# Convolution state and last rows of a gated MLP: 88-column transposes in place of 16- and 10-column ones, and spare products in five widths

## The chip, the cores and the metric

The kernel runs on one core of one Trainium2 chip. The metric is the device time of one execution in microseconds (us); the figure given is the median of several runs. Engines: TensorE (PE), its weight loads (PEld), VectorE (DVE), ScalarE (ACT), GpSimd (POOL) and SyncE (SP, which issues most transfers). TensorE's clock is granted at one of two levels, 1.2 or 2.4 GHz.

## What is computed

One decoder layer for a prompt of 512 tokens and 8 sample tokens, each sample with 4096 cached keys: a gated linear recurrence beside latent attention, an output projection, and an MLP with a width-3 causal convolution between its up-projection and its gate. The change is in the MLP. In the reference:

```
def causal_dwconv(x, buf, w, b):
    k = w.shape[0]
    s = x.shape[1]
    xx = jnp.concatenate([buf.astype(x.dtype), x], axis=1)
    out = b + xx[:, 0:s] * w[0]
    for j in range(1, k):
        out = out + xx[:, j:j + s] * w[j]
    return out, xx[:, xx.shape[1] - (k - 1):]
...
    h2 = rms_norm(x, lp['norm2_g']) * (1.0 + scale2) + shift2
    up, ffn_buf_new = causal_dwconv(h2 @ lp['w_up'], ffn_buf, lp['ffn_conv_w'], lp['ffn_conv_b'])
    val, gt = jnp.split(up, 2, axis=-1)
    x = x + gate2 * ((jax.nn.gelu(gt) * val) @ lp['w_down'])
```

`ffn_buf` is the convolution state, for each of the 8 samples the last two rows of 5632 channels (zeros for the prompt). Outputs are the layer's rows and the new states, among them `ffn_buf_new`: the last two rows of the prompt and, for each sample, its old second row and its new row.

## The kernel before

Activations lie with channels on the 128 partitions and the 520 tokens (512 of the prompt, 8 samples) along the free dimension. Every large product is made in float32 out of three products of rounded halves (`three`: high x high, high x low, low x high), each in two column halves of 260. TensorE's instructions are written out by hand in order, as are those of every other engine; semaphores join them. Four PSUM buffers of two banks are handed out in a fixed rotation: `job(n)` numbers the jobs, `claim` makes TensorE wait until the buffer's last job was read, `full` and `free_value` tell of a job that was written and read.

**Up-projection.** After the output projection TensorE sums the squares of the second norm (`J_N2`). ScalarE forms the root, VectorE scales each of 8 blocks of normed rows (L2379), ScalarE rounds it (L1813), VectorE subtracts for the low half (L2384). The up-products of 44 channel blocks follow (22 values, 22 gates): in the first lap block k waits for its split rows, later ones for weights rounded by ScalarE (L1798) and subtracted by VectorE (L2363). ScalarE copies each product out (`evacuate`, L1821); GpSimd keeps the last two prompt columns and the 8 sample columns of each block in `UT` (L904, 128 x 10); VectorE runs the convolution, in which the samples read the state from `FS`.

**The state's turn (job `J_FST`).** SP loads the state into `fs_tok` (L754), 16 rows (sample, row) of 5632 channels on 16 partitions. TensorE, between the norm's sum and the first up-product, runs 4 spare products of 128 x 256 float32 (`keep_busy`, L923, two records each), waits for the load, and turns the state with 44 transposes of 16 x 128, one for each channel block (the transposes' helper is L912). VectorE copies the result into `FS` (L2400) after the last split of normed rows.

**Down-projection.** Eight output blocks of 22 steps; for block m+2, ScalarE rounds and VectorE subtracts weights while block m+1 runs (`down_high`, `down_low`), and SP loads them (L774). After blocks 1, 3 and 5 TensorE turns the last rows: 16, 16 and 12 transposes of `UT[:, channel block, :]` (128 x 10) into two PSUM buffers (`J_FT`). ScalarE copies them into `ft_tok` (10 partitions, L1863) after its share of the weights for blocks 3, 5 and 7, and SP stores them in six pieces (`last_rows`, L766 and L767). In block 7, `first_columns` turns the finished output rows for the prompt (`J_Y`), and a short tail turns the last columns and the samples (`J_YL`, `J_YS`).

Of the kernel before, what the change touches and what calls it, by code (L numbers as in the profile page):

```python
# [28 lines left out]
ACT = mybir.ActivationFunctionType  # L29
# [3 lines left out]
P = 128  # L33
D = 1024
KT = D // P
NP, NS = 512, 8
# [154 lines left out]
def job(n):  # L191

    return n % 4 + 4 * (USED[n % 4] + n // 4)
# [66 lines left out]
J_WO = [job(n) for n in (0, 1, 2, 11, 4, 5, 6, 8)]  # L260
J_N2, J_FST = job(9), job(10)
UP0 = KT + 4
J_DOWN = [job(UP0 + 2 * FT + 4 * (m // 2) + m % 2) for m in range(KT)]
J_FT = [job(UP0 + 2 * FT + 4 * (n // 2) + 2 + n % 2) for n in range(6)]
Y0 = UP0 + 2 * FT + 4 * ((KT - 1) // 2)
J_Y = [job(Y0 + n) for n in (2, 3, 6, 7)]
J_YL, J_YS = job(Y0 + 4), job(Y0 + 10)


def up_job(n):  # L270
# [4 lines left out]
def build(nc, t):  # L275
    with ExitStack() as ctx:
        def sb(name, shape, dt=F32):
            return ctx.enter_context(nc.sbuf_tensor(name, shape, dt))
# [25 lines left out]
        page_of = sb("page_of", [P, NS], I32)  # L304
        row_of = sb("row_of", [P, NS], I32)
        half_of = sb("half_of", [P, 2, NS], I32)
        UT = sb("UT", [P, 2 * FT, 10])
        FS = sb("FS", [P, 2 * FT, 2 * NS])
        rw_at = -(-nc.sbuf_base // 32) * 32
        RW = sb("RW", [P, 12288])  # L310
# [55 lines left out]
        newrow = new_all[0:1, :].rearrange("p (s d) -> p s d", s=NS)  # L366

        fs_free = FS[:, :, :].rearrange("p m n -> p (m n)")
        ut_free = UT[:, :, :].rearrange("p m n -> p (m n)")
        GROUP = 32  # L370
        KWW = 4 * NOPE + 4
        latH = nc.alloc_sbuf_tensor_at("latents_high", [P, 3, 4 * P], FR, offset=rb_at + 4 * 2096)
# [73 lines left out]
        UU = [RW[:, 8192 + 2 * UW * e:8192 + 2 * UW * (e + 1)].rearrange("p (g n) -> p g n", g=2) for e in range(2)]  # L446
        CV = [RW[:, 8192 + 4 * UW + T * g:8192 + 4 * UW + T * (g + 1)] for g in range(2)]
        GE = RW[:, 8192 + 4 * UW + 2 * T:8192 + 4 * UW + 3 * T]
        fs_tok = RB[0:2 * NS, 0:2 * FF]
        y_tok = [RB[:, D * n:D * n + D] for n in range(5)]  # L450
        y_last = RB[:, 0:4 * D].rearrange("p (n d) -> p n d", n=4)[:, :, D - P:D]
        ft_tok = sq[0:10, :, :].rearrange("p k n -> p (k n)")[:, 1536:1536 + 2 * D]
        assert 2 * FT * P <= KT * T + 1536

        def ft_width(n):

            return min(D, 2 * FF - D * n)


        ps = [ctx.enter_context(nc.psum_tensor(f"ps{i}", [P, 2, 512], F32)) for i in range(4)]  # L460
# [6 lines left out]
        def flat(j):  # L467
            return ps[j % 4][:, :, :].rearrange("p a b -> p (a b)")
# [129 lines left out]
        def claim(eng, j, lap=0):  # L598
            if j // 4 >= 1 or not isinstance(lap, int):
                eng.wait_ge(psum_free[j % 4], j // 4 + lap)  # L600

        def free_value(j, lap=0):
            return j // 4 + 1 + lap
# [42 lines left out]
        def _(sp):  # L646
# [104 lines left out]
            for m in range(2):  # L751
                up_weights(m, bass.ds(P * m, P))
            full(sp, J_WO[KT - 1])
            sp.dma_start(fs_tok, t["state_ffn_conv"].rearrange("l b r w -> (l b r) w")).then_inc(s_fst, 16)  # L754
            wd = t["w_down"].rearrange("l (k p) n -> p (l k) n", p=P)
            with sp.Fori(1, FT // 2) as i:
                for e in range(2):
                    sp.wait_ge(s_wlo, 4 * i + 2 * e - 2)
                    up_weights(e, bass.ds(2 * P * i + P * e, P))

            def last_rows(r):

                for j in J_FT[2 * r:2 * r + 2]:
                    sp.wait_ge(psum_free[j % 4], free_value(j))
                c, w = 2 * D * r, min(2 * D, 2 * FF - 2 * D * r)
                sp.dma_start(t["o_ffn_conv_p"][0, 0, :, c:c + w], ft_tok[0:2, 0:w]).then_inc(s_kept, 16)  # L766
                sp.dma_start(t["o_ffn_conv_s"][0, :, 1, c:c + w], ft_tok[2:10, 0:w]).then_inc(s_kept, 16)  # L767

            for m in range(KT):
                if m == 1:  # L770
                    full(sp, up_job(2 * FT - 1))
                else:
                    sp.wait_ge(s_wlo, 2 * FT + 3 * max(m - 1, 0))
                sp.dma_start(wdn[:, m % 2, :, :], wd[:, :, P * m:P * m + P]).then_inc(s_wdn[m % 2], 16)  # L774
                if m == 5:
                    last_rows(0)
            last_rows(1)
            last_rows(2)
            for n in range(4):
                sp.wait_ge(psum_free[J_Y[n] % 4], free_value(J_Y[n]))  # L780
                sp.dma_start(t["o_y_p"][0, P * n:P * n + P, 0:D - P], y_tok[n][:, 0:D - P]).then_inc(s_out, 16)
# [1 line left out]
            sp.dma_start(t["o_y_p"].rearrange("b (n p) d -> p (b n) d", p=P)[:, :, D - P:D], y_last).then_inc(s_out, 16)  # L783
            sp.wait_ge(psum_free[J_YS % 4], free_value(J_YS))
            sp.dma_start(t["o_y_s"].rearrange("b s d -> (b s) d"), y_tok[4][0:NS, :]).then_inc(s_out, 16)
            sp.wait_ge(s_kept, 16 * 6)
            sp.wait_ge(s_out, 16 * 16)


# [1 line left out]
        def _(pool):  # L791
# [108 lines left out]
            with pool.Fori(0, FT // 2) as i:  # L900
                for e in range(2):
                    for g in range(2):
                        pool.wait_ge(psum_free[(up_job(2 * e + g)) % 4], free_value(up_job(2 * e + g), i))
                        nc.gpsimd.tensor_copy(UT[:, bass.ds(FT * g + 2 * i + e, 1), :], UU[e][:, g, NP:UW]).then_inc(s_ut, 1)  # L904


        @block.tensor
        def _(pe):
            mm = nc.tensor.matmul

            def tr(out, in_, n):
                return nc.tensor.transpose(out, in_, ident[0:n, 0:n])  # L912
# [7 lines left out]
            def keep_busy(scratch, n):  # L920

                for _ in range(n):
                    mm(scratch, ones, cst[:, 0:2 * P], start=True, stop=True)  # L923
# [479 lines left out]

            j = J_FST
            claim(pe, j)
            keep_busy(flat(j)[:, 768:1024], 4)
            pe.wait_ge(s_fst, 16)
            for m in range(2 * FT):
                last = tr(flat(j)[:, 2 * NS * m:2 * NS * m + 2 * NS], fs_tok[:, P * m:P * m + P], 2 * NS)
            last.then_inc(psum_full[j % 4], 1)  # L1410

            def up_products(e, g, k):
# [41 lines left out]
            for m in range(KT):  # L1454
                j = J_DOWN[m]
                claim(pe, j)
                for k in range(FT):
                    for n, (a, b) in enumerate(PIECES):
                        if k == a:
                            pe.wait_ge(s_wlo, 2 * FT + 3 * m + n + 1)  # L1460
                    if m == 0 and k in (0, FT - 2, FT - 1):
                        pe.wait_ge(s_hid, max(k + 1, FT - 2))
                    if m == KT - 1 and k in (4, 14):
                        first_columns(k // 14 * 2)
                    last = three(j, wdH[m % 2], wdL[m % 2], k, actH, actL, k, k == 0, k == FT - 1)
                last.then_inc(psum_full[j % 4], 1)
                if m % 2 == 1 and m < KT - 1:

                    pe.wait_ge(s_ut, 2 * FT)
                    for n in (m - 1, m):  # L1470
                        j = J_FT[n]
                        claim(pe, j)
                        for c in range(0, ft_width(n), P):
                            last = tr(flat(j)[0:10, c:c + P], UT[:, KT * n + c // P, :], P)
                        last.then_inc(psum_full[j % 4], 1)

            claim(pe, J_YS)
            for k in range(KT - 1):
# [10 lines left out]
        def _(act):  # L1489
# [364 lines left out]
            mlp(FT // 2 - 1, 1, 0)  # L1854
            for m in range(1, KT):
                down_high(m)
                if m >= 3 and m % 2 == 1:
                    if m > 3:
                        act.wait_ge(s_kept, 16 * (m - 3))
                    for n in (m - 3, m - 2):  # L1860
                        j, w = J_FT[n], ft_width(n)
                        full(act, j)
                        A(ft_tok[:, D * (n % 2):D * (n % 2) + w], flat(j)[0:10, 0:w], ACT.Copy).then_inc(psum_free[j % 4], 1)  # L1863
            for n in (1, 3):
                j = J_Y[n]
                full(act, j)
# [6 lines left out]
        def _(dve):  # L1873
# [523 lines left out]
                    scaled(k + 2)  # L2397

            full(dve, J_FST)
            V.tensor_copy(FS[:, :, :].rearrange("p m n -> p (m n)"), flat(J_FST)[:, 0:4 * FT * NS]).then_inc(psum_free[J_FST % 4], 1)  # L2400
            dve.wait_ge(psum_free[J_FST % 4], free_value(J_FST))
            for e in range(2):
                V.memset(UU[e][:, :, 0:2], 0.0).then_inc(s_pads, 1)
# [91 lines left out]
```

## Time and profile before

| | us |
|---|---|
| median of 3 runs | 964.74 |
| lowest and highest run | 963.88, 965.33 |
| span of the profiled execution | 963.0 |
| TensorE busy in the span | 932.5 |
| VectorE busy | 648.3 |
| ScalarE busy | 527.2 |
| GpSimd busy | 190.4 |

The span runs from the first to the last instruction of one profiled execution. Busy times are sums over stages with different limits. The chain that ended last is followed back from the last instruction to what released each step; work on it sets the time, work beside it does not. A mean length of one TensorE instruction is longer than its pace, since they overlap; the pace is read from the chain.

### The profile page before, as it was taken

What the parts mean: (1) busy time and instruction counts of PE and PEld (TensorE: products, weight loads), DVE (VectorE), ACT (ScalarE), POOL (GpSimd) and SP (SyncE); (2) the same over time, 40 slices, a digit from 0 to 9 for tenths busy, and PEclk for the clock granted to TensorE, in tenths of its full rate; (3) what the DMA queues carried; (4) which work ended last, traced back from release to release, by engine and by line L of the source; (5) the groups of instructions that cost most, each with busy time, mean ns of one, the idle gap of its engine ahead of it and who ended that gap; (6) DMA issues with size and microseconds to landing.
All of it is one profiled execution on the core that took longest, in us unless ns stands there. A gap on an engine that the chain in (4) does not pass through costs nothing.

```text
span 963.0 us, 20520 instructions
## 1 busy us (share of the span) xinstructions
PE 932.5 (97%) x7954; PEld 872.2 (91%) x7954; DVE 648.3 (67%) x1241; ACT 527.2 (55%) x1188; POOL 190.4 (20%) x191
## 2 busy tenths in 40 slices
PE   5899999999999999999999999999999999999998
PEld 3588876799999999999899989999999999999997
DVE  2893378588798987988873667777777777713221
ACT  2414845798989889898872344444444443312111
POOL 0031223323433334333440210010000011000000
PEclk9999999999999999999999999999999999999999
DMA  9986633300221202202121433333333332652202
GB/s 336 325 271 221 219 132 106 138 2 24 88 92 42 88 24 97 102 24 89 45 67 45 110 59 89 88 87 87 95 99 100 97 87 60 171 134 61 65 3 90
DMA packets 106819, 100.16 MB, mean 104 GB/s; under 512 B 7135, under 2 KB 95471, under 8 KB 104654
## 3 DMA queue, kind: packets, MB, share of 16 engines
q1 hardware_dynamic: 102950, 77.91, 27.7%
q0 software_dynamic: 3456, 20.97, 6.1%
q8 instruction: 50, 0.82, 0.3%
q10 hardware_dynamic: 340, 0.27, 0.1%
q14 instruction: 23, 0.19, 0.1%
HBM read 96.41 MB, written 2.94 MB: 103 GB/s over the span
## 4 chain that ended last, share of the span: by engine, by line
PE 88%; DVE 4%; ACT 3%; DMA 2%; issue 1%; SPq 0%; POOL 0%; DVEq 0%; ACTq 0%; POOLq 0%
PE ps L917 51%; PE ps L1303 19%; PE ps L912 7%; DMA RW<-w_ada 2%; PE ps L950 2%; PE ps L1210 2%; PE ps L1261 2%; PE ps L1298 1%; PE ps L1089 1%; PE ps L923 1%; PE ps L1236 1%; DVE input_low L1940 1%; ACT qrot L1725 0%; DVE up_weights_low L2363 0%; DVE RB L2379 0%
## 5 line engine op out<-in xcount | busy, mean ns | idle before, releaser
L917 PE MATMUL ps<-normed_high,up_weights_high 128*128 128x260 f32 x704 | 142.5, 284 | 0.1
L917 PE MATMUL ps<-normed_high,up_weights_low 128*128 128x260 f32 x704 | 142.5, 284 | 0.0
L917 PE MATMUL ps<-normed_low,up_weights_high 128*128 128x260 f32 x704 | 142.2, 284 | 0.0
L855 POOL TENSOR_TENSOR latents_low<-RB,latents_high 128x512 fp32r<-128x512 f32 (+1 forms) x72 | 86.2, 1197 | 168.8 <-ACT latents_high L1682 160.3
L1303 PE MATMUL ps<-key_weights_high,latents_high 128*128 128x260 f32 x528 | 116.4, 302 | 0.8 <-ACT RB L1729 0.7
L1798 ACT ACTIVATE up_weights_high<-RW 128x1024 fp32r<-128x1024 f32 x44 | 46.5, 1060 | 128.0 <-PE ps L917 128.0
L917 PEld LDWEIGHTS ps<-normed_high,up_weights_high 128*128 128x128 f32 x704 | 108.9, 189 | 0.6 <-DVE normed_low L2384 0.6
L917 PEld LDWEIGHTS ps<-normed_high,up_weights_low 128*128 128x128 f32 x704 | 109.2, 190 | 0.0
L917 PEld LDWEIGHTS ps<-normed_low,up_weights_high 128*128 128x128 f32 x704 | 108.7, 189 | 0.0
L1303 PE MATMUL ps<-key_weights_high,latents_low 128*128 128x260 f32 x528 | 106.3, 283 | 0.0
L1303 PE MATMUL ps<-key_weights_low,latents_high 128*128 128x260 f32 x528 | 106.2, 282 | 0.0
L1303 PEld LDWEIGHTS ps<-key_weights_high,latents_high 128*128 128x128 f32 x528 | 81.3, 189 | 3.5 <-issue 1.4
L1303 PEld LDWEIGHTS ps<-key_weights_high,latents_low 128*128 128x128 f32 x528 | 81.5, 189 | 0.0
L1303 PEld LDWEIGHTS ps<-key_weights_low,latents_high 128*128 128x128 f32 x528 | 81.0, 188 | 0.0
L2363 DVE TENSOR_TENSOR up_weights_low<-RW,up_weights_high 128x1024 fp32r<-128x1024 f32 x44 | 54.9, 1250 | 33.5 <-ACT up_weights_high L1798 29.0
L904 POOL COPY UT<-RW 128x10 f32 x44 | 24.7, 560 | 243.6 <-ACT RW L1821 243.6
L917 PE MATMUL ps<-hidden_high,down_weights_high 128*128 128x260 f32 x352 | 71.5, 284 | 1.3 <-issue 1.3
L2277 DVE TENSOR_REDUCE FS<-kvT 128x8 f32<-128x512 f32 x88 | 59.7, 679 | 18.3 <-ACT kvT L1725 18.3
L917 PE MATMUL ps<-hidden_high,down_weights_low 128*128 128x260 f32 x352 | 70.8, 282 | 0.0
L917 PE MATMUL ps<-hidden_low,down_weights_high 128*128 128x260 f32 x352 | 70.7, 282 | 0.0
L2277 DVE TENSOR_REDUCE FS<-krT 128x8 f32<-128x512 f32 x88 | 59.7, 678 | 16.0 <-ACT krT L1725 15.5
L2277 DVE TENSOR_REDUCE FS<-qrot 128x8 f32<-128x512 f32 x88 | 59.7, 678 | 5.4 <-ACT qrot L1725 5.4
(335 smaller groups left out, 2107.0 us busy)
## 6 DMA issues: line engine op xcount, KB each, us to landing
RW<-w_ada SPq DMA_DIRECT2D x24, 1024.0 KB, 7.5
RW<-w_up SPq DMA_DIRECT2D x44, 512.0 KB, 5.0
RW<-w_down SPq DMA_DIRECT2D x8, 1408.0 KB, 7.1
RW<-w_in SPq DMA_DIRECT2D x11, 512.0 KB, 6.6
RB<-w_o SPq DMA_DIRECT2D x8, 512.0 KB, 4.3
RB<-x_prompt SPq DMA_DIRECT2D x2, 1024.0 KB, 13.2
o_y_p<-RB SPq DMA_DIRECT2D x4, 448.0 KB
cst<-consts SPq DMA_DIRECT2D x1, 845.0 KB, 12.6
```

The lines of the kernel that those rows point to most:

```text
L855: nc.gpsimd.tensor_tensor(latL[:, g % 3, c:4 * P], turned[:, g % 3, c:4 * P], latH[:, g % 3, c:4 * P].bitcast(F32), ALU.subtract).then_inc ...
L904: nc.gpsimd.tensor_copy(UT[:, bass.ds(FT * g + 2 * i + e, 1), :], UU[e][:, g, NP:UW]).then_inc(s_ut, 1)
L912: return nc.tensor.transpose(out, in_, ident[0:n, 0:n])
L917: last = mm(ps[j % 4][rows[0]:rows[1], h, 0:H], lhsT, src[:, h * H:(h + 1) * H], start=start, stop=stop)
L923: mm(scratch, ones, cst[:, 0:2 * P], start=True, stop=True)
L950: last = mm(flat(j)[32 * g:32 * g + 32, 0:256], cT[:, k, :], ring[:, q if n < 2 else q % 2, kk, 256 * g:256 * g + 256], start=(k == 0), st ...
L1210: last = mm(bank(name)[:, at:at + w], headq[0:QK, P * n:P * n + P], headk[0:QK, 0:w], start=True, stop=True)
L1261: last = mm(bank("pv")[r:r + GROUP, 0:KV], snd_all[e][:, HEADS * n:HEADS * n + GROUP], lat[e][:, n, :], start=(n < 4), stop=(n >= KTILES - 4))
L1303: last = mm(kslot(j)[:, h, 0:KWW], a[:, g % 3, at:at + P], b[:, e, h, :], start=(i == 0), stop=(i == 2))
L1798: A(wuH[:, KT * g:KT * g + KT, :], wup[:, c, KT * g:KT * g + KT, :], ACT.Copy).then_inc(s_whi, 1)
L2277: V.tensor_reduce(ssd[e][:, HEADS * c:HEADS * c + HEADS], sqd[c % 3].rearrange("p (m d) -> p m d", d=NOPE), AX.X, ADD).then_inc(s_sqr, 1)
L2363: V.tensor_tensor(wuL[:, KT * g:KT * g + KT, :], wup[:, c, KT * g:KT * g + KT, :], wuH[:, KT * g:KT * g + KT, :].bitcast(F32), SUB).then_i ...
```

## The change

The state is loaded as 88 rows (row of the state, channel block) by 8 samples of 128 channels, so that each of 8 transposes turns one sample's two rows in all 44 channel blocks: 88 x 128 into 128 x 88. The results lie in two PSUM banks, four samples in each, and VectorE copies them to `FS`, whose layout stays, in two copies. In place of the 4 spare products stand 15, three each of 512, 256, 288, 260 and 128 columns, with rounded up-weights as both operands, behind a wait for ScalarE's first rounding of up-weights.

`UT` is stored token by token (10 x 44 instead of 44 x 10), so GpSimd's copies write with a stride of 44, and two tokens by 44 channel blocks are one operand of 128 x 88. Five transposes after product block 1 turn all last rows into 88 partitions by 5 x 128 in one PSUM buffer; one copy of ScalarE and three stores of SP replace six of each. The jobs of the down-projection are numbered anew, so that the product blocks go round all four buffers.

```
-J_DOWN = [job(UP0 + 2 * FT + 4 * (m // 2) + m % 2) for m in range(KT)]
-J_FT = [job(UP0 + 2 * FT + 4 * (n // 2) + 2 + n % 2) for n in range(6)]
-Y0 = UP0 + 2 * FT + 4 * ((KT - 1) // 2)
-J_Y = [job(Y0 + n) for n in (2, 3, 6, 7)]
-J_YL, J_YS = job(Y0 + 4), job(Y0 + 10)
+DOWN0 = UP0 + 2 * FT
+J_FT = job(DOWN0 + 2)
+J_DOWN = [job(DOWN0 + m + (m >= 2)) for m in range(KT)]
+J_Y = [job(DOWN0 + KT + n) for n in (1, 2, 3, 5)]
+J_YL, J_YS = job(DOWN0 + KT + 4), job(DOWN0 + KT + 6)
...
-        UT = sb("UT", [P, 2 * FT, 10])
+        UT = sb("UT", [P, 10, 2 * FT])
...
-        fs_tok = RB[0:2 * NS, 0:2 * FF]
+        fs_tok = RB[0:4 * FT, 0:NS * P].rearrange("p (b c) -> p b c", b=NS)
...
-            sp.dma_start(fs_tok, t["state_ffn_conv"].rearrange("l b r w -> (l b r) w")).then_inc(s_fst, 16)
+            sp.dma_start(fs_tok, t["state_ffn_conv"].rearrange("l b r (m c) -> (l r m) b c", c=P)).then_inc(s_fst, 16)
...
+            def last_rows():
+
+                sp.wait_ge(psum_free[J_FT % 4], free_value(J_FT))
+                sp.dma_start(t["o_ffn_conv_p"].rearrange("l b r (m c) -> (l b r m) c", c=P), ft_tok[:, 0:P]).then_inc(s_kept, 16)
+                for i in range(2):
+                    sp.dma_start(t["o_ffn_conv_s"][0, i:NS:2, 1, :].rearrange("q (m c) -> m q c", c=P),
+                                 ft_tok[2 * FT * i:2 * FT * (i + 1), P:5 * P].rearrange("p (q c) -> p q c", q=4)).then_inc(s_kept, 16)
...
-                        nc.gpsimd.tensor_copy(UT[:, bass.ds(FT * g + 2 * i + e, 1), :], UU[e][:, g, NP:UW]).then_inc(s_ut, 1)
+                        nc.gpsimd.tensor_copy(UT[:, :, bass.ds(FT * g + 2 * i + e, 1)], UU[e][:, g, NP:UW].unsqueeze(2)).then_inc(s_ut, 1)
...
             claim(pe, j)
-            keep_busy(flat(j)[:, 768:1024], 4)
+            pe.wait_ge(s_whi, 1)
+            for n in (512, 256, 288, 260, 128):
+                for _ in range(3):
+                    mm(flat(j)[:, 512:512 + n], wuH[:, 5, :], wuH[:, 0:4, :].rearrange("p k n -> p (k n)")[:, 0:n], start=True, stop=True)
             pe.wait_ge(s_fst, 16)
-            for m in range(2 * FT):
-                last = tr(flat(j)[:, 2 * NS * m:2 * NS * m + 2 * NS], fs_tok[:, P * m:P * m + P], 2 * NS)
+            for b in range(NS):
+                c = 512 * (b // 4) + 4 * FT * (b % 4)
+                last = tr(flat(j)[:, c:c + 4 * FT], fs_tok[:, b, :], 4 * FT)
             last.then_inc(psum_full[j % 4], 1)
...
-                if m % 2 == 1 and m < KT - 1:
-
+                if m == 1:
                     pe.wait_ge(s_ut, 2 * FT)
-                    for n in (m - 1, m):
-                        j = J_FT[n]
-                        claim(pe, j)
-                        for c in range(0, ft_width(n), P):
-                            last = tr(flat(j)[0:10, c:c + P], UT[:, KT * n + c // P, :], P)
-                        last.then_inc(psum_full[j % 4], 1)
+                    claim(pe, J_FT)
+                    for q in range(5):
+                        last = tr(flat(J_FT)[0:4 * FT, P * q:P * q + P], UT[:, 2 * q:2 * q + 2, :].rearrange("p i m -> p (i m)"), P)
+                    last.then_inc(psum_full[J_FT % 4], 1)
...
-                if m >= 3 and m % 2 == 1:
-                    if m > 3:
-                        act.wait_ge(s_kept, 16 * (m - 3))
-                    for n in (m - 3, m - 2):
-                        j, w = J_FT[n], ft_width(n)
-                        full(act, j)
-                        A(ft_tok[:, D * (n % 2):D * (n % 2) + w], flat(j)[0:10, 0:w], ACT.Copy).then_inc(psum_free[j % 4], 1)
+                if m == 3:
+                    full(act, J_FT)
+                    A(ft_tok, flat(J_FT)[0:4 * FT, 0:5 * P], ACT.Copy).then_inc(psum_free[J_FT % 4], 1)
...
-            V.tensor_copy(FS[:, :, :].rearrange("p m n -> p (m n)"), flat(J_FST)[:, 0:4 * FT * NS]).then_inc(psum_free[J_FST % 4], 1)
+            for h in range(2):
+                ins = V.tensor_copy(FS[:, :, NS * h:NS * h + NS].rearrange("p m n -> p n m"),
+                                    ps[J_FST % 4][:, h, 0:2 * FT * NS].rearrange("p (n m) -> p n m", n=NS))
+                st.did(ins) if h == 0 else ins.then_inc(psum_free[J_FST % 4], 1)
```

## Rows read from the trace of the kernel before

**Rows 1.** The page: share of the span by engine in the chain.

```profile
PE 88%; DVE 4%; ACT 3%; DMA 2%; issue 1%; SPq 0%; POOL 0%; DVEq 0%; ACTq 0%; POOLq 0%
```

**Rows 2.** Chain in order of time, from 565 us: start us, us, engine, tile, line.

```profile
565.49 0.66 DVE RB L2379
566.15 0.67 DVE normed_low L2384
...
566.87 253.77 PE ps L917 x2100
...
853.91 1.75 PE ps L912 x16
855.66 31.73 PE ps L917 x264
...
920.86 1.31 PE ps L912 x12
...
940.92 1.53 PE ps L912 x14
...
956.98 0.02 issue
```

**Rows 3.** TensorE's groups by form: count | busy us, mean ns | idle before.

```profile
L917 PE MATMUL ps<-hidden_high,down_weights_high 128*128 128x260 f32 x352 | 71.5, 284 | 1.3 <-issue 1.3
L912 PE MATMUL ps<-cst,RB 16*128 16x16 f32 x44 | 2.9, 208 | 0.6 <-DMA RB<-state_ffn_conv 0.6
```

**Rows 4.** Timeline of TensorE, 556.5 to 577 us: start, us, line, operation.

```profile
559.22 1.89 PE L923 MATMUL ps<-cst 128*128 128x256 f32 x8
561.74 2.88 PE L912 MATMUL ps<-cst,RB 16*128 16x16 f32 x44 [0.62 <-DMA RB<-state_ffn_conv]
564.55 0.51 PE L917 MATMUL ps<-normed_high,up_weights_high 128*128 128x260 f32 x2
...
567.47 0.64 PE L917 MATMUL ps<-normed_low,up_weights_high 128*128 128x260 f32 x2
567.90 0.64 PE L917 MATMUL ps<-normed_high,up_weights_low 128*128 128x260 f32 x2
...
569.58 0.45 PE L917 MATMUL ps<-normed_high,up_weights_high 128*128 128x260 f32 x2
```

**Rows 5.** Stretches: length, busy us of PE PEld DVE ACT POOL, granted clock, DMA.

```profile
561.00:566.00 5.00, 4.37 (x54) 4.03 (x54) 4.86 (x11) 2.17 (x3) 0.00 (x0) 1.00 0.79 183
566.10:569.40 3.30, 3.25 (x15) 2.95 (x14) 3.30 (x7) 2.01 (x3) 0.00 (x0) 0.50 0.00 0
569.60:575.00 5.40, 5.40 (x47) 5.40 (x46) 4.15 (x8) 1.51 (x3) 0.00 (x0) 1.00 0.00 0
```

**Rows 6.** Timelines of VectorE and ScalarE, 556 to 580 us.

```profile
563.42 0.74 DVE L2384 SCALAR_TENSOR_TENSOR normed_low<-RB,modT,normed_high 128x512 fp32r<-128x512 f32 x1
...
572.92 0.89 DVE L2400 COPY FS<-ps 128x704 f32<-128x704 f32 x1
...
575.91 0.59 ACT L1821 ACTIVATE RW<-ps 128x520 f32<-128x520 f32 x1
```

**Rows 7.** Transfers: KB each and median landing; then landing times of the up-weights.

```profile
RB<-state_ffn_conv SPq DMA_DIRECT2D x1, 352.0 KB, 5.4
RW<-w_down SPq DMA_DIRECT2D x8, 1408.0 KB, 7.1
...
DMA to landing us min/median/max: 3.8/5.0/7.4
```

**Rows 8.** The page: GpSimd's copies of the last rows.

```profile
L904 POOL COPY UT<-RW 128x10 f32 x44 | 24.7, 560 | 243.6 <-ACT RW L1821 243.6
```

**Rows 9.** Timelines of SyncE and ScalarE in the down-projection, 850 to 880 us.

```profile
858.91 2.56 SPq L766 DMA_DIRECT2D o_ffn_conv_p<-sq  x1
...
876.05 0.40 SPq L774 DMA_DIRECT2D RW<-w_down  x1
...
871.62 2.75 ACT L1831 ACTIVATE down_weights_high<-RW 128x384 fp32r<-128x384 f32 x3 [13.06 <-PE ps L917]
```

More of the change, by code:

```diff
@@ L368, in build @@
         fs_free = FS[:, :, :].rearrange("p m n -> p (m n)")
-        ut_free = UT[:, :, :].rearrange("p m n -> p (m n)")
+        ut_free = UT[:, :, :].rearrange("p n m -> p (n m)")
         GROUP = 32
@@ L448, in build @@
         GE = RW[:, 8192 + 4 * UW + 2 * T:8192 + 4 * UW + 3 * T]
-        fs_tok = RB[0:2 * NS, 0:2 * FF]
+        fs_tok = RB[0:4 * FT, 0:NS * P].rearrange("p (b c) -> p b c", b=NS)
         y_tok = [RB[:, D * n:D * n + D] for n in range(5)]
         y_last = RB[:, 0:4 * D].rearrange("p (n d) -> p n d", n=4)[:, :, D - P:D]
-        ft_tok = sq[0:10, :, :].rearrange("p k n -> p (k n)")[:, 1536:1536 + 2 * D]
+        ft_tok = sq[0:4 * FT, :, :].rearrange("p k n -> p (k n)")[:, 1536:1536 + 5 * P]
         assert 2 * FT * P <= KT * T + 1536
-        def ft_width(n):
-            return min(D, 2 * FF - D * n)
         ps = [ctx.enter_context(nc.psum_tensor(f"ps{i}", [P, 2, 512], F32)) for i in range(4)]
@@ L759, in _ @@
                     up_weights(e, bass.ds(2 * P * i + P * e, P))
[L761 to L767, printed above, removed]
+            def last_rows():
[4 more added lines that the diff above has]
+                                 ft_tok[2 * FT * i:2 * FT * (i + 1), P:5 * P].rearrange("p (q c) -> p q c", q=4)).then_inc(s_kept, 16)
             for m in range(KT):
@@ L775, in _ @@
                 if m == 5:
-                    last_rows(0)
-            last_rows(1)
-            last_rows(2)
+                    last_rows()
             for n in range(4):
@@ L785, in _ @@
             sp.dma_start(t["o_y_s"].rearrange("b s d -> (b s) d"), y_tok[4][0:NS, :]).then_inc(s_out, 16)
-            sp.wait_ge(s_kept, 16 * 6)
+            sp.wait_ge(s_kept, 16 * 3)
             sp.wait_ge(s_out, 16 * 16)
```

## The prediction

> **What bounds the kernel now.** I read the chain that ended last first. TensorE carries 88% of it [rows 1]. Followed in order of time, the chain enters TensorE's products of the up-projection at 566.87 us, stays there for 253.77 us on end, and then goes through product blocks and turns of the down-projection, all on TensorE, until 956.98 us [rows 2]. The reader is to see two things in it. First, the turns of the last rows stand inside the down-projection as pieces of the chain of their own: two of 16 transposes, 1.75 us each (one is shown), and one of 12, 1.31 us. No engine waits for their result there, but each delays the products behind it. Second, ahead of 566.87 the chain runs through ScalarE and VectorE (root of the norm, then scaling and splitting the normed rows), so TensorE's work on the convolution state between 559 and 564.5 us is beside the path. Next I read the same groups by their form for the price of one [rows 3], then the engines and TensorE's clock around the state [rows 4 to 6], then queues and covers [rows 7 to 9]. The profiled execution has a span of 963.0 us; the median of the runs is 964.74, so 1.7 us lie outside the span. I take differences from the span and put them on the median.
>
> **Last rows, turned in 5 instead of 44.** A transpose here has the rows as its weights and streams the 128 columns of the identity; the new ones have 88 columns of weights where the old had 10, and stream the same 128. In the chain 44 old ones take 1.75 + 1.75 + 1.31 = 4.81 us, 0.109 each [rows 2]. The turns of the output have the widest weights, 128 x 128: 14 in 1.53 us [rows 2], again 0.109 each. So the width of the weights has no price in the chain, and nothing is left over per block. Five cost 0.55 us. Removed: 4.81 - 0.55 = **4.26 us**, all of it on the path. The new block stands after the second product block, where the first old one stood, and by then all last rows are kept: the last of them was copied while the first product block still ran, since GpSimd follows the up-products by one copy of about half a microsecond [rows 8].
>
> What follows the turn is off the path. ScalarE has one copy of 88 x 640 instead of six of up to 10 x 1024 and waits 13 us per block there [rows 9]. SP has three stores instead of six. The first of those issues took 2.56 us from 858.91, and the next weight load behind them was only issued at 876.05, when its buffer came free [rows 9]; three issues at 2.56 each would end near 867 and still hide. Weight loads land 7.1 us after issue [rows 7], and each is wanted a product block (15.9 us [rows 2]) later. The new numbering of the PSUM buffers gives every product block a buffer last used at least as long ago as before. At the end the second pair of output turns takes a buffer that the first pair (940.92 in the chain [rows 2]) filled, as before, and ten of the block's 22 steps lie between, time for a copy out. Nothing is gained or lost there.
>
> **The state, turned in 8 instead of 44, behind 15 spare products.** Before: 8 records of spare products 559.22 to 561.11, a wait to 561.74 for the state's load, 44 turns until 564.55 [rows 4]. After: the spare products have 3 x (512 + 256 + 288 + 260 + 128) = 4332 columns. The trace has no such product outside the split-weight work. At the pace of the down-products (264 of 260 columns in 31.73 us [rows 2, 3], so 0.12 each) they take 2.0 us; at the pace of the old spare products (8 of 256 columns in 1.89 us) 4.0 us. I take 2.0, since their operands are the rounded weights of the up-products; end 561.2, at worst 563.2. Eight turns cost between 0.06 (the 16-column ones, 2.9 us for 44 [rows 3]) and 0.11 each, so 0.5 to 0.9 us: they end between 562.2 and 564.1. The first normed row block is split at 564.16 (563.42 + 0.74) [rows 6], so either way the up-products now start at 564.2 instead of 564.55. That 0.35 us is worth nothing: the third block's products wait for VectorE again until 566.87 [rows 2], and VectorE hands over one block every 1.33 us (0.66 to scale, 0.67 to split [rows 2, 6]). I count **0**. If the turns were late, the six products of a block take 0.72 us of each 1.33, so TensorE could start as late as 566.6 and still meet the fifth block on time.
>
> The new wait, for the up-weights' first rounded half, is met before it is reached: ScalarE rounds that half between the squares whose sum TensorE takes just before. Behind it stand the state's turns and all up-products, but it ends first.
>
> The state's load changes from 16 pieces of 22 KB to 704 of 512 bytes. It landed 5.4 us after issue; the up-weight loads, also in 512-byte pieces and half as large again, land after 3.8 to 7.4, median 5.0 [rows 7]. I take 5.0 and keep 7.4: landing at 561.3 to 563.7, turns done by 564.6, inside the slack above. The two weight loads issued behind it are wanted after 575.91 [rows 6].
>
> The Trainium skill speaks against this edit: its page "DMA: Bandwidth & Descriptors", section "Why a DMA increments its semaphore by 16 and not by 1", has a copy run on the largest number of engines up to 16 that divides the slowest dimension, which is 16 for 16 partitions and 11 for 88. By it an engine would carry 64 pieces, as many as in an up-weight load, so the sum would stay 0; no run so far shows it.
>
> VectorE copies the turned state once (0.89 us); now twice, half each, writing with a stride. I bound the pair by 0.9 and 1.8 us (each as dear as the whole). It ends at 573.81; what stands behind it on VectorE (two small clears) is wanted by ScalarE only when it empties the first up-product at 575.91 [rows 6], 2.1 us later: 0 either way. GpSimd's 44 copies of the last rows write with a stride; one takes 0.56 us and the engine is idle 5.5 us before each (243.6 / 44) [rows 8], so even five times the price hides.
>
> **TensorE's clock** is the open term. It fell to 1.2 GHz (granted 0.50) after 566.0 and was back at 2.4 GHz after 569.5 [rows 5]. Before it fell the engine was recorded busy 4.4 of 5 us, but 2.9 of that were 16-column turns [rows 4, 5]. The fall cost almost nothing: the fifth block is ready at 566.82 + 2 x 1.33 = 569.48 [rows 2] and its products began at 569.58 [rows 4]. In the new kernel the engine idles for up to 2 us before 564.2 and then does the same products with gaps; I expect the same fall in the same place, worth -0.1 to 0.1.
>
> [...]
>
> **Sum.** -4.26 + 0: 958.7 us of span, 964.74 - 4.26 = **960.5 us**.
>
> **Rivals.**
> *The clock falls later* (chance 0.12). The slow stretch is 3.5 us long. Should it begin at the fifth block or later, where TensorE is the bound, pairs go every 0.43 (567.47 to 567.90 [rows 4]) instead of 0.24 us and about 3.5 x (1 - 0.24 / 0.43) = 1.5 us are lost: 962.0. For it: the gaps until 569.5 are there in both kernels. Against: in the trace the clock was down during the gaps and back when they ended.
> *The saving does not arrive* (0.04): the weights of the next block bind the down-projection once the turns are gone, and the time stays at 964.7. Against it: ScalarE waits 13 us per block for TensorE there [rows 9].
> *The state lands late, slower* (0.03). The up-products wait behind the turns. Up to a landing near 565.7 all is hidden; from there each microsecond costs one. It decides against the change 4.3 + 1.9 us later, at 572 us or 15.7 us after issue. At 18 us after issue the time would be 960.5 + (574.3 - 565.7) = 969. For it: 704 pieces instead of 16, on a queue that nothing passes. Against it: no up-weight load, with 1024 such pieces, took over 7.4.
>
> **Numbers.** Forecast 0.81, rivals 0.12, 0.04 and 0.03. The three runs before spread by 0.9 below and 0.6 above their median, and the front may give or take some tenths: the forecast's own range is 959.3 to 961.4. With the clock's rival the range is 959.3 to 962.3; what lies outside is about two in ten. A change under 0.2% (1.9 us) could not be told from none by such runs. Faster holds the forecast and the clock's rival, less the part of it in which two slow stretches come: 0.92; same 0.05; slower 0.03.
>
> **What would show it.** Right: one piece of 5 turns near 853.9 in the chain, about 0.55 us, product blocks of 15.9 us otherwise unbroken, up-products from about 564.2, chain entering TensorE for good near 566.9. Wrong: turns well over 0.11 us each, an idle gap of TensorE after 570 us, the granted clock at 0.50 after 569.5, or state turns starting after 565.

## The result and the profile after

The changed kernel takes 958.93 us (median of 4 runs, 957.92 to 959.91) beside 964.31 us for the kernel before (4 runs, 963.54 to 965.33: the three on record before the prediction and a fourth). The ratio is 0.9943, 95% interval 0.9929 to 0.9957. The forecast was a gain of 4.26 us; 5.38 were measured, and 958.93 lies 0.4 below the low end of the range. The profiled execution has a span of 956.9 us, 6.1 less than before.

The chain of waits after, in order of time (start us, us, engine, tile, line), answers [rows 2]:

```profile
555.29 1.11 PE ps L911 x4
...
567.70 251.12 PE ps L911 x2088
818.82 1.31 issue
820.13 31.97 PE ps L911 x264
852.10 0.55 PE ps L906 x5
852.64 82.22 PE ps L911 x684
...
952.32 0.75 PE ps L906 x5
```

Three rows of the chain before that [rows 2] doesn't hold, for comparison:

```profile
557.12 1.11 PE ps L917 x4
...
820.64 1.31 issue
...
958.40 0.75 PE ps L912 x5
```

Read three distances. From the first sum of the second norm (555.29) to the end of the up-products (818.82) are 263.53 us; the chain before had 557.12 to 820.64, which is 263.52. So in this pair the state's part of the change is worth nothing, in either direction. From the first down-product (820.13) to the last turns (952.32) are 132.19 us; before, 821.95 to 958.40, 136.45. The difference is 4.26 us: one piece of 5 turns in 0.55 us stands where 44 took 4.81, and nothing else in the down-projection moved. The rest, 557.12 - 555.29 = 1.83 us, lies ahead of the norm, where both kernels issue the same instructions. Of 6.1 us, 4.26 are the change and 1.83 are not.

TensorE's timeline from 557 us (start, us, line, operation, in brackets the idle time before and what ended it) answers [rows 4]:

```profile
557.21 2.43 PE L1403 MATMUL ps<-up_weights_high 128*128 128x512 f32 x15
559.75 0.82 PE L906 MATMUL ps<-cst,RB 88*128 88x88 f32 x8
562.49 0.48 PE L911 MATMUL ps<-normed_high,up_weights_high 128*128 128x260 f32 x2 [1.92 <-DVE normed_low L2375]
...
567.70 0.51 PE L911 MATMUL ps<-normed_high,up_weights_high 128*128 128x260 f32 x2 [0.34 <-DVE normed_low L2375]
```

A stretch of after, with the columns of [rows 5] (length, busy us and count of PE, PEld, DVE, ACT, POOL, granted clock, DMA share, GB/s):

```profile
561.00:566.00 5.00, 2.90 (x18) 2.34 (x18) 4.96 (x10) 2.48 (x4) 0.00 (x0) 1.00 0.20 48
```

The turns end at 560.6, then TensorE idles for 1.92 us until VectorE hands over the first normed block, and then waits some 0.3 us for each further block until 567.70. VectorE paces this stretch before and after. In this execution the clock did not fall here: the granted clock is 1.00 from 561 until 575 us too, where the kernel before had 0.50 from 566.1 to 569.4 [rows 5].

Then the covers of the edits. VectorE's timeline after, with the two copies to FS and what it idles for behind them, answers [rows 6]:

```profile
571.09 1.39 DVE L2392 COPY FS<-ps 128x352 f32<-128x352 f32 x2
...
574.21 1.22 DVE L2354 TENSOR_TENSOR up_weights_low<-RW,up_weights_high 128x1024 fp32r<-128x1024 f32 x1 [1.58 <-ACT up_weights_high L1793]
```

ScalarE's timeline, with the one copy of the last rows and the rounding of the next block's weights, answers [rows 9]:

```profile
854.84 0.68 ACT L1854 ACTIVATE sq<-ps 88x640 f32<-88x640 f32 x1
868.62 2.74 ACT L1826 ACTIVATE down_weights_high<-RW 128x384 fp32r<-128x384 f32 x3 [13.10 <-PE ps L911]
```

SyncE's timeline, with the three stores and the next weight load, answers [rows 9] too:

```profile
857.04 2.84 SPq L760 DMA_DIRECT2D o_ffn_conv_p<-sq  x1
859.91 0.86 SPq L762 DMA_DIRECT2D o_ffn_conv_s<-sq  x2
873.05 0.41 SPq L770 DMA_DIRECT2D RW<-w_down  x1
```

The page's group of GpSimd's copies (busy us, mean ns, then idle before) answers [rows 8]:

```profile
L898 POOL COPY UT<-RW 128x10 f32 x44 | 25.5, 579 | 242.7 <-ACT RW L1816 242.7
```

Each stays beside the path: VectorE idles 1.58 us behind the FS copies, ScalarE 13.10 us per block, SP 12 us between the stores and the next load, and GpSimd pays 0.02 us more per copy.

**Where the other 1.83 us came from.** Four places of TensorE's timeline in unchanged code: the last products ahead of a block of 16 narrow ones (`BD`), the two `QRS` turns behind it, the narrow turns of `OLR`, and the first product behind the next norm's root. In the kernel before:

```profile
163.61 1.02 PE L1097 MATMUL ps<-RB,kvT 128*128 128x512 f32 x2
...
169.41 0.43 PE L1159 MATMUL ps<-QRS,cst 32*128 32x64 f32 x2
...
507.67 1.85 PE L1376 MATMUL ps<-cst,OLR 128*128 128x8 f32 x16
...
518.49 0.51 PE L917 MATMUL ps<-recurrent_high,output_weights_high 128*128 128x260 f32 x2 [0.85 <-ACT rs L1498]
```

And in the kernel after:

```profile
162.06 1.02 PE L1091 MATMUL ps<-RB,kvT 128*128 128x512 f32 x2
...
169.39 0.43 PE L1153 MATMUL ps<-QRS,cst 32*128 32x64 f32 x2
...
507.49 1.85 PE L1370 MATMUL ps<-cst,OLR 128*128 128x8 f32 x16
...
516.72 0.51 PE L911 MATMUL ps<-recurrent_high,output_weights_high 128*128 128x260 f32 x2 [0.84 <-ACT rs L1493]
```

The new kernel's execution was 1.55 us ahead at 162 us, out of the start, which is the same code. Both chains wait there for two loads of weights (`w_ada`), and the second execution got them 1.06 and 0.37 us sooner. In the chain of the kernel before:

```profile
5.00 15.52 DMA RW<-w_ada
...
50.80 8.41 DMA RW<-w_ada
```

And of the kernel after:

```profile
4.89 14.46 DMA RW<-w_ada
...
49.62 8.04 DMA RW<-w_ada
```

It lost the lead by 169.4 (7.33 us from the first to the second row, against 5.80), and won 1.59 from 507.5 to 516.7 (9.23 us against 10.82). Both follow the granted clock. Stretches of the kernel before around 511:

```profile
505.00:511.00 6.00, 6.00 (x111) 5.64 (x104) 1.45 (x5) 0.50 (x1) 0.00 (x0) 1.00 0.32 93
511.50:514.80 3.30, 3.30 (x13) 2.98 (x13) 0.77 (x1) 1.89 (x4) 0.00 (x0) 0.50 0.41 121
```

And of the kernel after:

```profile
165.70:169.00 3.30, 3.05 (x4) 1.17 (x4) 1.65 (x4) 1.84 (x5) 3.16 (x7) 0.50 0.97 375
511.00:515.00 4.00, 4.00 (x25) 3.65 (x24) 1.10 (x1) 2.22 (x4) 0.00 (x0) 1.00 0.40 116
```

The profiled execution before fell to 1.2 GHz at 511.4 and not at 166; the one after fell at 165.6 and not at 511. On the path a fall costs 1.53 us at 166 and 1.59 at 511 in this pair, so the two falls cancel, and 1.55 of the 1.83 us are the start.

**Theories.** A: the change gives the 4.26 us of the last rows and nothing else; what the first result shows beyond that is how falls of the clock and the start came out in the profiled pair, and repeats will give about 4.3. B: the state's part, or its spare products, gave the other microsecond, by sparing the clock a fall. C: the gain is something other than the turns (fewer stores, the new order of buffers). The expectations number theories of their own; in the first four, theory 1 is A, theory 2 is B, and theory 3 has the last rows' part worth all 5.4 us.

### The profile page after: what moved, and what is told of

Same layout as the page of the kernel before. It is cut to its first block, busy times and chain, and to the rows that moved or that the text cites. A ratio compares the mean times of both kernels' runs of the same rounds, so it can differ in the third digit from the quotient of the medians.

```text
span 956.9 us, 20371 instructions
## 1 busy us (share of the span) xinstructions
PE 925.5 (97%) x7886; PEld 865.2 (90%) x7886; DVE 648.1 (68%) x1242; ACT 522.6 (55%) x1183; POOL 191.2 (20%) x191
## 4 chain that ended last, share of the span: by engine, by line
PE 89%; DVE 4%; ACT 3%; DMA 2%; issue 1%; SPq 0%; POOL 0%; DVEq 0%; ACTq 0%; POOLq 0%
PE ps L911 51%; PE ps L1297 20%; PE ps L906 7%; DMA RW<-w_ada 2%; PE ps L944 2%; PE ps L1204 2%; PE ps L1255 2%; PE ps L1292 1%; PE ps L1083 1%; PE ps L917 1%; PE ps L1230 1%; DVE input_low L1931 1%; DVE RB L2370 0%; ACT qrot L1720 0%; DVE up_weights_low L2354 0%
```

## The experiments

All times are us. "Before" is the kernel before on the same chip: 964.63 (29 runs) for the first four, 964.98 (11) for the next four, 964.07 (17) for the last four.

| kernel | median (runs) | ratio to before, 95% | norm to end of up-products | first down-product to last turns | clock fell near 166, 511 |
|---|---|---|---|---|---|
| before, after (profiled) | 964.31 (4), 958.93 (4) | 0.9943, 0.9929 to 0.9957 | 263.52, 263.53 | 136.45, 132.19 | before: 511; after: 166 |
| e_rows | 958.81 (6) | 0.9949, 0.9932 to 0.9966 | 264.02 | 132.17 | none |
| e_state | 964.08 (12) | 1.0002, 0.9980 to 1.0024 | 263.54 | 136.45 | 166 |
| e_again | 960.18 (12) | 0.9952, 0.9932 to 0.9972 | 263.53 | 132.18 | 166, 511 |
| e_oldspare | 960.42 (12) | 0.9963, 0.9947 to 0.9978 | 263.52 | 132.19 | 166, 511 |
| e_nospare | 959.45 (5) | 0.9945, 0.9932 to 0.9958 | 263.52 | 132.19 | 166, 511 |
| e_fillgap | 960.42 (6) | 0.9952, 0.9940 to 0.9965 | 263.52 | 132.19 | 166, 511 |
| e_fill166 | 957.78 (5) | 0.9932, 0.9919 to 0.9945 | 263.52 | 132.19 | none |
| e_four | 961.00 (1) | one run | 263.53 | 133.83 | 166 |
| e_after2 | 960.03 (12) | 0.9960, 0.9944 to 0.9977 | 263.52 | 132.19 | 166, 511 |
| e_fill166b | 958.27 (5) | 0.9935, 0.9922 to 0.9948 | 263.52 | 132.18 | none |
| e_wide | 959.04 (5) | 0.9950, 0.9938 to 0.9963 | 263.52 | 132.18 | 166 |
| e_widefill | 958.43 (5) | 0.9942, 0.9929 to 0.9955 | 263.52 | 132.20 | none |

The two distances are read from each kernel's own chain, as above; only e_rows's chain does not pass the norm, whose sum begins at 554.39 in its timeline. The expectations count to the start of the last product instead: 263.24 and 130.48 us in after. The ratios are those on record, and are not the quotients of the two medians.

**e_rows: the last rows' part alone** (the changed kernel with the state as before).

```
-        fs_tok = RB[0:4 * FT, 0:NS * P].rearrange("p (b c) -> p b c", b=NS)
+        fs_tok = RB[0:2 * NS, 0:2 * FF]
...
+            keep_busy(flat(j)[:, 768:1024], 4)
...
+            for m in range(2 * FT):
+                last = tr(flat(j)[:, 2 * NS * m:2 * NS * m + 2 * NS], fs_tok[:, P * m:P * m + P], 2 * NS)
```

> The last rows' part alone: UT token by token, 5 turns after product block 1, one copy, three stores, new numbering of the jobs; the state's load, spare products and turn as before. Theory 1 (the turns are worth 4.26 us, and the other 1.1 us of the measured gain is where TensorE's clock happened to fall elsewhere in the kernel): 4.3 us faster than before, the same as the whole change. Theory 2 (the state's part is worth the other 1.1 us by sparing a fall of the clock): 4.3 us faster, 1.1 slower than the whole change. Theory 3 (the last rows' part is worth all of it): 5.4 us faster.

Measured: 958.81, 5.8 below before, with the down-projection's 132.17. So the 4.26 us are all in this part. By the median alone the result is nearer to theory 3's 5.4 than to theory 1's 4.3; but the down-projection gives 4.28, and the profiled execution has neither the fall at 166 nor the one at 511. From the norm to the end of the up-products half a microsecond was lost here. The piece of the old turns in its chain, and a stretch of its trace, tell why:

```profile
558.62 3.57 PE ps L906 x44
```

```profile
560.50:567.20 6.70, 6.70 (x40) 6.66 (x39) 6.67 (x12) 3.56 (x5) 0.00 (x0) 0.50 0.15 35
```

The clock fell at 560.4, in the middle of the 44 turns, which took 3.57 us in place of 2.88, and stayed down for 6.8 us. So the up-products began late, TensorE never waited and became the pace itself: 264.02 in place of 263.52.

**e_state: the state's part alone**, the reverse of e_rows.

```
+            pe.wait_ge(s_whi, 1)
+            for n in (512, 256, 288, 260, 128):
...
+            for b in range(NS):
+                c = 512 * (b // 4) + 4 * FT * (b % 4)
+                last = tr(flat(j)[:, c:c + 4 * FT], fs_tok[:, b, :], 4 * FT)
```

> The state's part alone: load in 704 pieces, 15 spare products of five widths, 8 turns, two copies; the last rows as before. Theory 1: 0 (within 0.5 us of before). Theory 2: 1.1 us faster. Theory 3: 0.

Measured: 964.08 beside 964.63, ratio 1.0002. In its chain the up-products end 263.54 us after the start of the norm's sum, and the pieces of 16 old turns are back:

```profile
556.21 1.11 PE ps L917 x4
...
819.75 1.31 issue
...
853.02 1.75 PE ps L912 x16
```

The state's part, with its spare products, is worth nothing that 12 runs can tell. Theory B loses its first half.

**e_again: the changed kernel once more**, no edit.

> The changed kernel once more, unaltered, in more rounds. Theory 1: about 4.3 us faster than before, the earlier 5.4 being chance of a few runs. Theories 2 and 3: 5.4 us faster again.

Measured: 960.18 over 12 runs, from 957.24 to 963.77, 4.45 below before, which is theory A's figure. Its profiled span is 960.0, 3.1 longer than the first profile's, and all of that is ahead of the norm, as its chain shows:

```profile
558.39 1.12 PE ps L911 x4
...
821.92 1.31 issue
```

Its stretches at the three places:

```profile
167.70:171.00 3.30, 3.30 (x7) 1.16 (x5) 1.51 (x3) 1.55 (x5) 3.01 (x4) 0.50 1.02 421
512.40:515.60 3.20, 3.20 (x14) 3.03 (x14) 1.18 (x2) 2.22 (x4) 0.00 (x0) 0.50 0.18 51
567.00:570.30 3.30, 3.30 (x16) 3.25 (x17) 3.30 (x6) 1.63 (x3) 0.00 (x0) 0.50 0.00 0
```

The same kernel fell three times here, at 167.6, 512.3 and 566.9. The third cost nothing (263.53). So which falls come is not fixed by the kernel.

**e_oldspare: the changed kernel with the old spare products.**

```
-            pe.wait_ge(s_whi, 1)
-            for n in (512, 256, 288, 260, 128):
-                for _ in range(3):
-                    mm(flat(j)[:, 512:512 + n], ...)
+            keep_busy(flat(j)[:, 768:1024], 4)
```

> The changed kernel with the four old spare products of 128 x 256 float32 in place of the 15 of five widths. Theory 1: as the changed kernel. Theory 2: 1.1 us slower than the changed kernel if the new spare products are what holds the clock, equal to it if the wider turns are. Theory 3: as the changed kernel.

Measured: 960.42 beside e_again's 960.18 on the same chip, 263.52. The five widths have no effect of their own that these runs show.

**e_nospare: no spare products at all**, the 15 products and the wait ahead of them taken out.

```
-            pe.wait_ge(s_whi, 1)
-            for n in (512, 256, 288, 260, 128):
-                for _ in range(3):
-                    mm(flat(j)[:, 512:512 + n], ...)
```

> The changed kernel without its 15 spare products. Theory 1 (from the norm's sum to the last up-product the time is VectorE's and then TensorE's pace, whatever the clock does before the fifth block): the clock falls earlier or longer, that stretch stays within 0.5 us of its 263.2, the time within 0.5 us of the changed kernel. Theory 2 (the spare products hold the clock and that is worth a microsecond): that stretch grows by 1 us or more, and the time with it.

Measured: 959.45, and 263.52 again, though the clock stayed down longer, as this stretch shows:

```profile
561.80:568.40 6.60, 4.38 (x20) 4.41 (x21) 6.50 (x13) 3.26 (x5) 0.00 (x0) 0.50 0.22 53
```

VectorE was busy for 6.50 of these 6.60 us. While it sets the pace, 1.2 GHz is enough, and spare products defend a clock that nobody needs there.

**e_fillgap: spare products where TensorE idles**, between the state's turns and the first up-product.

```
                 tr(flat(j)[:, c:c + 4 * FT], fs_tok[:, b, :], 4 * FT)
+            for _ in range(12):
+                last = mm(flat(j)[:, 352:512], ones, cst[:, 0:160], start=True, stop=True)
             last.then_inc(psum_full[j % 4], 1)
```

> The changed kernel with 12 more spare products of 160 columns between the state's turn and the first up-product, so that TensorE isn't idle there. Theory 1: 263.2 us from the norm's sum to the last up-product as before, and no change of the time. Theory 2: fewer falls of the clock there and up to 1 us faster.

Measured: 960.42, 263.52, no fall near 566 in its trace, and no time won. Nor was any lost, though the up-products began 8.00 us after the start of the norm's sum, in after 7.20. Theory B is left with nothing: not by fewer spare products, nor by more.

**e_four: the last rows turned four times over** (20 turns into the same places).

```
-                    for q in range(5):
+                    for q in 4 * list(range(5)):
```

> The changed kernel with its 5 turns of the last rows done four times over (20 turns, the same result). All on the path at 0.109 each: the down-projection's products from first to last take 130.48 + 15 x 0.109 = 132.1 us. If turns of 88 columns could hide between products it would stay at 130.5.

Measured, in one run: the piece of turns in the chain grew from 0.55 to 2.18 us, and the down-projection from 132.19 to 133.83. The chain:

```profile
852.72 2.18 PE ps L906 x20
```

15 turns more cost 1.64 us, 0.109 each, with stores and buffers unchanged. At that price the 39 turns that the change saves are worth 4.25 us, the whole difference of the down-projection, so nothing is left for theory C.

**e_fill166 and e_fill166b: spare products where the fall at 166 starts.** TensorE waits for VectorE 0.60 us ahead of the narrow `BD` products and 0.32 behind them. Both gaps are filled; the kernel was run on two chips.

```
             keys_and_values(2)
+            keep_busy(spare, 2)
             claim(pe, J_QA)
...
+            keep_busy(spare, 1)
             keys_and_values(3)
```

> The changed kernel with three spare products of 128 x 256 float32 around the samples' key products near 164 us, where TensorE has 16 products of 8 columns and idles, and where the clock fell in four of six traces. Theory 1 (the spread of the runs, and the 1.1 us by which the first result passed the forecast, come from falls of the clock and from loads ahead of the changed part): fewer falls there, 0.5 to 1.5 us faster than the changed kernel; nothing behind the norm's sum changes. If the 8-column products alone bring the fall, no gain, and 0.3 us slower at most.

> The kernel with three spare products near 164 us again, beside the changed kernel on one chip. Theory 1: 1 to 2 us faster than it and a narrower spread. Rival (the first such result was chance): the same as the changed kernel.

Measured: 957.78 and 958.27. The second beside 960.03 for the changed kernel on the same chip (e_after2), 1.8 lower; the two intervals overlap by a hair (0.9948, 0.9944). In both traces the fall at 166 is gone, and the distance of the rows shown above, from the last `RB,kvT` products to the `QRS` turns, is 6.04 us in each. TensorE's timeline of e_fill166:

```profile
162.12 1.02 PE L1091 MATMUL ps<-RB,kvT 128*128 128x512 f32 x2
162.98 1.03 PE L917 MATMUL ps<-cst 128*128 128x256 f32 x4
163.93 1.95 PE L1150 MATMUL ps<-d,BD 64*128 64x8 f32 x16
165.81 0.70 PE L917 MATMUL ps<-cst 128*128 128x256 f32 x2
...
168.16 0.43 PE L1155 MATMUL ps<-QRS,cst 32*128 32x64 f32 x2
```

The fill costs 0.24 us against an execution without a fall (5.80, before and e_rows) and saves 1.1 to 1.3 where there is one (7.33 in after, 7.16 in e_again). The median gained more than that, 1.8 us: neither of the two traces has the fall at 511, which e_after2's has, and whether the fill has a part in that isn't shown. By its medians it is the fastest version here; that it beats the changed kernel rests on what the traces show at 166, since the intervals touch.

**e_after2: the changed kernel a third time**, beside the last three.

> The changed kernel a third time, on the same chip as the three that follow. Theory 1: 4.3 us faster than before within half a microsecond, and a spread of runs of 3 us or more, since the clock falls at 166 us, at 511 us, or not, from one execution to the next. Rival (the first result's 5.4 us is what the change is worth): 5.4.

Measured: 960.03 over 12 runs, 957.39 to 967.77, 4.04 below before, with falls at 165.9, 510.6 and 565.3. That is theory 1's 4.3 and not the rival's 5.4.

**e_wide: the narrow products widened.** The products of `BD` and the turns of `OLR` stream 64 columns in place of 8, with the same weights; the surplus columns are not read.

```
-                last = mm(flat(J_QA)[:, NS * h:NS * h + NS], ..., gq8[:, h, :], ...)
+                last = mm(flat(J_QA)[:, NS * HEADS * h:NS * HEADS * (h + 1)], ..., gq8.rearrange("p h n -> p (h n)"), ...)
...
-                last = mm(flat(j)[:, HEADS * n:HEADS * n + HEADS], OLR[:, n, :], C("pick", HEADS), ...)
+                last = mm(flat(j)[:, 64 * n:64 * n + 64], OLR[:, n, :], C("pick", 64), ...)
...
```

> The changed kernel with its two groups of 16 records of 8 columns (the samples' key products near 164 us, the turn of their latent mix near 508 us) widened to 64 columns of the same weights, the surplus columns unread. Theory 1 (products of few columns, paced by their weights, come before the falls at 166 and 511 us): the records keep their pace of about 0.1 us, the clock falls less often there, and the time is 1 to 2 us below the changed kernel. Rival (only idle time brings the fall): same as the changed kernel.

Measured: 959.04, 1.0 below e_after2 on the same chip, with intervals that overlap, so the runs don't decide between theory and rival. Sixteen products eight times as wide take 0.04 to 0.05 us more in all, by TensorE's timeline:

```profile
163.82 2.00 PE L1149 MATMUL ps<-d,BD 64*128 64x64 f32 x16 [0.59 <-DVEq L2153]
...
507.82 1.89 PE L1370 MATMUL ps<-cst,OLR 128*128 128x64 f32 x16
```

The fall at 166 stayed (166.8), the one at 511 is not in the trace; but the first profile of the changed kernel lacks it too, so one trace doesn't show that the width took it away.

**e_widefill: both.**

> Both: three spare products near 164 us and the two widened groups. Theory 1: no fall at 166 us, few at 511 us, 1.5 to 3 us below the changed kernel, 6 to 7 below before. Rival: as the kernel with the spare products alone.

Measured: 958.43, and the five runs lie within 0.67 us (957.97 to 958.64). That is the rival's figure: the spare products alone gave 958.27, and before is 5.6 higher, not 6 to 7. The widening adds nothing that shows. Its clock was granted in full at both places, and it fell nowhere in the span. The stretches:

```profile
166.00:170.00 4.00, 4.00 (x16) 2.47 (x16) 2.64 (x8) 3.25 (x10) 3.71 (x8) 1.00 0.99 390
511.00:515.00 4.00, 4.00 (x21) 3.26 (x19) 0.31 (x1) 1.43 (x3) 0.00 (x0) 1.00 0.43 131
```

## Why the prediction was right, and where it was wrong

**The last rows.** 4.26 us were forecast, and the down-projection is 4.25 to 4.28 shorter in every trace with this part (e_four, with its extra turns, aside). The pace of 0.109 us per turn, taken from turns of 10 and of 128 columns of weights, holds for 88 (0.55 for 5, 1.64 for 15 more). Their covers held too: one store issue of 2.84 and two of 0.43 us ended 12 us ahead of the next load.

**The state.** Right at 0, and e_state shows it. The spare products took 2.5 us from start to turns (forecast 2.0 to 4.0) and the 8 turns 0.82 (0.5 to 0.9). They began at 559.75, when the load that SP had issued at 554.44 landed, after 5.3 us (taken as 5.0, bound 7.4); TensorE's first weight load of the turns had waited 0.25 us for it. What the Trainium skill's page "DMA: Bandwidth & Descriptors", section "Why a DMA increments its semaphore by 16 and not by 1", says of the number of engines was brought against this load; it landed as early as the old one (5.4 us), and how many engines carried it, no row here shows. The two FS copies took 1.39 us, between the bounds of 0.9 and 1.8, under cover.

One reading in this part was too generous, the slack for late turns: "the six products of a block take 0.72 us of each 1.33" holds at 2.4 GHz alone, where e_fillgap, 0.8 us later than after, lost nothing. At 1.2 GHz the six take 1.30 us in e_rows, TensorE hardly catches up, and there up-products begun 7.74 us after the start of the norm's sum, inside that slack (566.6 is 9.48 after it in before), lost 0.50. The prediction counted the slack and the fall apart; one trace doesn't tell how much of the 0.50 is the late start and how much the length of the fall.

**The clock at 566.** Right that it is worth nothing, wrong that it would be there: it did not fall in the profile after. With it failed one of the signs of being right, the chain entering TensorE for good near 566.9: it entered at 567.70, which is 569.5 on the scale of before, since at 2.4 GHz TensorE waits for VectorE up to the fifth block. In the eleven traces with both parts it fell somewhere from 561 to 567 in seven and not in four, and the distance is 263.52 or 263.53 in all. The idle time doesn't tell which: in the profile after 1.92 us idle, busy 2.90 of 5.00, went by at 1.00, and in e_again the same gap, 2.22 us there, was followed by a fall. The rival, a fall late enough to cost 1.5 us, came in no trace; the nearest is e_rows, where an early and long one cost 0.5.

**The step that failed is the range** ("The three runs before spread by 0.9 below and 0.6 above their median, and the front may give or take some tenths"). Its term was mis-sized: the front, put at some tenths, gave 1.83 us in the profiled pair. The two falls of the clock cancel in that pair (1.59 won, 1.53 lost); 1.55 us of it came from the start, with two weight loads on the chain 1.06 and 0.37 us shorter in code that both kernels share, and that was luck. In the medians 1.12 us of the 5.38 are beyond the forecast gain, and the kernel before itself came out 0.43 lower with a fourth run; the two together put 958.93 1.55 below the forecast. What the runs without a trace had at the start, at 166 and at 511 isn't on record; that the 1.12 were chance rests on the repeats. An unchanged kernel spreads over 957.2 to 963.8 in the 12 runs of e_again, with medians of 958.93 (4 runs), 960.18 and 960.03 (12 each). Three runs can't show that, but the trace of before could show a part of it: it has a fall to 0.50 at 511.5 where TensorE never idles, on the path, worth 1.59 us, and I read the granted clock only near the change. Counting that fall as one that a run may lack takes 960.5 to 958.9, and the low end to there or below it. The forecast itself stands: gains of 4.45 and 4.04 in the long repeats beside 4.26, and its ratio, 960.48 / 964.74 = 0.9956, is inside the interval of all three measurements of the changed kernel, of the first by a hair (0.9957).

**What stays open.** Why the same kernel falls at 511 in one execution and not in another was not settled, nor why the loads at the start take longer in one than in another: over the fourteen traces the last `RB,kvT` products ahead of `BD` begin between 161.6 and 163.6 us, and the profile before is the latest of them. The fall at 166 is in all nine traces with the state's new part and no fill there, and in neither of the two with the old one, though nothing issued before 554 us differs; e_state's median (0.55 below before) gives no cost for it, while e_rows, with the old part, came out 1.4 below e_again on the same chip, with intervals that overlap. With two traces on one side I don't call it an effect; that the new state's part costs up to a microsecond at 166 isn't excluded.

## What to carry over

Price transposes on TensorE by their number, not by the width of what they turn: gathering the rows into fewer and wider operands was worth here the count saved times the pace in the chain (4.26 us forecast, 4.25 to 4.28 found), since TensorE was the path. Before a range is given, go through the granted clock of the whole trace, price each fall that lies on the path, and count it as something that a run may have or not have; do the same for loads that the chain waits for. Spare products belong where a fall is paid for, not where another engine sets the pace.

## What was not expected of the hardware

The same fall to 1.2 GHz cost 1.53 us at 166 (1.07 to 1.65 over the nine traces that have it), 1.59 at 511 and, in all but e_rows, nothing near 566. In the kernel before, the fall at 511 came behind a stretch in which TensorE is recorded busy for 6.00 of 6.00 us, products of 8 columns among them; in after, an idle time of 1.92 us ahead of 562.49 passed without one. Recorded busy time does not tell whether the clock will fall. And 16 products with 64 columns took 2.00 us where 16 with 8 took 1.95.
